# A two-block transformer kernel: seams between stages rebuilt, and scan products over all 128 rows

**Trace summary.** How to read it: one execution, slowest core, us unless ns; L and a number is a source line. 1 busy time by engine, 2 the same in 40 slices (tenths; PEclk the granted TensorE clock), 3 DMA queues, 4 the chain that set the end, 5 groups by cost and what they waited for, 6 DMA issues and landing times.

```text
span 3030.9 us, 56847 instructions
## 1 busy us (share of the span) xinstructions
PE 2950.7 (97%) x24321; PEld 2842.9 (94%) x24321; DVE 1708.5 (56%) x2588; ACT 1258.6 (42%) x1874; POOL 53.1 (2%) x102
## 2 busy tenths in 40 slices
PE   8999989999999999899999999998999999999999
PEld 8999989999999998898888888887999999999999
DVE  6467665554554445755656656664665545545444
ACT  5355444333333434544333333454444333334433
POOL 1000000000000000000000000000000000000000
PEclk9999999999999999999999999998999999999999
DMA  6665445555555555455233234443555555555554
GB/s 242 196 176 156 153 140 169 191 180 184 190 180 185 189 180 167 133 180 140 73 94 84 79 86 131 119 134 104 189 187 175 186 181 187 185 181 189 185 181 138
DMA packets 370319, 485.03 MB, mean 160 GB/s; under 512 B 12360, under 2 KB 181655, under 8 KB 370151
## 3 DMA queue, kind: packets, MB, share of 16 engines
q1 hardware_dynamic: 362752, 471.55, 49.5%
q0 software_dynamic: 4112, 7.88, 0.9%
q10 hardware_dynamic: 3302, 3.39, 0.4%
HBM read 475.76 MB, written 7.01 MB: 159 GB/s over the span
## 4 chain that ended last, share of the span: by engine, by line
PE 91%; DVE 6%; ACT 2%; issue 1%; DMA 0%; SPq 0%; ACTq 0%; DVEq 0%
PE psum L371 22%; PE psum L370 22%; PE psum L369 22%; PE psum L522 6%; PE psum L526 5%; PE psum L524 5%; PE psum L1749 3%; DVE w_lo L320 2%; ACT w_hi L311 1%; PE psum L1731 0%; DVE arena L803 0%; PE psum L2511 0%; DMA w_raw<-w_in 0%; ACT w_hi L504 0%; PE psum L350 0%
## 5 line engine op out<-in xcount | busy, mean ns | idle before, releaser
L369 PE MATMUL psum<-act_hi,w_hi 128*128 128x256 f32 (+2 forms) x5776 | 1630.5, 282 | 41.8 <-DVE w_lo L320 19.6
L370 PE MATMUL psum<-act_lo,w_hi 128*128 128x256 f32 (+2 forms) x5776 | 1636.0, 283 | 0.0
L371 PE MATMUL psum<-act_hi,w_lo 128*128 128x256 f32 (+2 forms) x5776 | 1633.7, 283 | 0.0
L320 DVE TENSOR_TENSOR w_lo<-w_raw,w_hi 128x1024 fp32r<-128x1024 f32 x728 | 859.2, 1222 | 877.0 <-ACT w_hi L311 877.0
L311 ACT ACTIVATE w_hi<-w_raw 128x1024 fp32r<-128x1024 f32 x728 | 730.9, 1051 | 1181.4 <-PE psum L371 1177.5
L369 PEld LDWEIGHTS psum<-act_hi,w_hi 128*128 128x128 f32 (+1 forms) x5776 | 1097.0, 190 | 48.0 <-DVE act_lo L894 18.8
L371 PEld LDWEIGHTS psum<-act_hi,w_lo 128*128 128x128 f32 (+1 forms) x5776 | 1098.2, 190 | 0.0
L370 PEld LDWEIGHTS psum<-act_lo,w_hi 128*128 128x128 f32 (+1 forms) x5776 | 1089.6, 189 | 0.3
L522 PE MATMUL psum<-act_hi,w_hi 128*128 128x256 f32 (+1 forms) x1280 | 392.5, 307 | 0.0
L526 PE MATMUL psum<-act_hi,w_lo 128*128 128x256 f32 (+1 forms) x1280 | 363.9, 284 | 0.0
L524 PE MATMUL psum<-act_lo,w_hi 128*128 128x256 f32 (+1 forms) x1280 | 363.7, 284 | 0.0
(11 more groups left out here) (385 smaller groups left out, 1559.5 us busy)
## 6 DMA issues: line engine op xcount, KB each, us to landing
w_raw<-w_in SPq DMA_DIRECT2D x128, 1024.0 KB, 5.7
w_raw<-w_down SPq DMA_DIRECT2D x88, 1024.0 KB, 5.1
w_raw<-w_gate_up SPq DMA_DIRECT2D x88, 1024.0 KB, 5.0
w_raw<-w_gate SPq DMA_DIRECT2D x44, 1024.0 KB, 5.2
w_raw<-w_up SPq DMA_DIRECT2D x44, 1024.0 KB, 5.2
w_raw<-w_out SPq DMA_DIRECT2D x16, 1024.0 KB, 5.2
w_raw<-w_o SPq DMA_DIRECT2D x16, 1024.0 KB, 5.0
w_raw<-w_branch_a SPq DMA_DIRECT2D x8, 1024.0 KB, 5.0
```

The lines of the kernel that those rows point to most:

```text
L320: nc.vector.tensor_tensor(w_lo[:, s % 2, 2 * h:2 * h + 2, 0:wd], w_raw[:, s % RAW, 2 * h:2 * h + 2, 0:wd], w_hi[:, s % 2, 2 * h:2 * h + 2, ...
L369: pe.matmul(dst, w1, x1, start=first, stop=False, skip_group_check=True)
L370: pe.matmul(dst, w1, x0, start=False, stop=False, skip_group_check=True)
L371: mm = pe.matmul(dst, w0, x1, start=False, stop=stop and k == UNIT_K - 1, skip_group_check=True)
```

**Timings so far.**

| what | value |
|---|---|
| median of 3 runs | 3034.46 us |
| profiled execution: its own time, its span | 3033.01 us, 3030.9 us |
| TensorE (PE) busy | 2950.7 us, 97% |
| VectorE (DVE) busy | 1708.5 us, 56% |
| ScalarE (ACT) busy | 1258.6 us, 42% |
| chain that ended last, by engine | PE 91%, DVE 6%, ACT 2% |
| scan and fox, about 1440 to 2060 us | PE and weight loads (PEld) both at 8 to 9 tenths |

**Reference program.**

```python
# block 1
mix = concat(diff_attention(...), short_conv(...)) @ w_out
x = x + rms_norm(mix, norm_mix_post)
hn = rms_norm(x, norm_ffn_pre)
f = (silu(hn @ w_gate) * (hn @ w_up)) @ w_down
x = x + rms_norm(f, norm_ffn_post)
# block 2, h = concat(meta, x)
proj = rms(h, n1) @ w_in_2                 # r, k, v, low-rank parts, fox, gates
S = S * w_t + (S a_t) b_t + v_t k_t        # RWKV state, 16 heads, computed in chunks of 128 tokens
y_t = S r_t
merged = g_a * (y_a @ w_a) + g_b * (y_b @ w_b)
h = h + merged @ w_o
h = h + (silu(gate) * up) @ w_dn           # gate, up = rms(h, n2) @ w_gu
```

**Change tried.** The split units of ffn and rkv now alternate between two sets of four PSUM banks (`by_turns`), as those of the last projections did. The sums of squares are made by two additions in place of a `tensor_reduce`, and more of the mean is summed by TensorE. The first four row tiles of the residual are scaled, added and split tile by tile (`add_first`), and the first unit of ffn and rkv goes through its tiles as each is split (`by_k`), after one wait for both halves of its `w_lo`. The load of the square-root table, the scalings by the gain and one weight split are issued earlier on ScalarE. In the last fox step, the value and weight transposes change places, side units are spread differently, and both first units of branch run behind the last output product. In the scan the products named below take all 128 rows; `state_h` holds the two heads as diagonal blocks, with zeros elsewhere. What is left out below moves semaphore counts and names.

```diff
+            pe.wait_ge(lo_ready, 2 * u + 2)
...
                 for k in range(UNIT_K):
-                    if k % 2 == 0:
-                        pe.wait_ge(lo_ready, 2 * u + k // 2 + 1)
                     pe.wait_ge(act_lo_ready, by_k + k0 + k + 1)
...
-        by_turns = [L[n] for n in ("branch", "w_o", "ffn2")]
+        by_turns = [L[n] for n in ("ffn", "rkv", "branch", "w_o", "ffn2")]
...
-                n = self.tok.stop - self.tok.start
-                nc.vector.wait_ge(group_sq, 4 * self.nth + g + 1)
-                nc.vector.tensor_reduce(self.parts[:, g, 0:n],
-                                        self.squares[:, 4 * g:4 * g + 4, 0:n].rearrange("p k t -> p t k"),
-                                        AX, ALU.add).then_inc(group_sum, 1)
+                n, v = self.tok.stop - self.tok.start, nc.vector
+                v.wait_ge(group_sq, 4 * self.nth + g + 1)
+                one, two = self.squares[:, 4 * g:4 * g + 2, 0:n], self.squares[:, 4 * g + 2:4 * g + 4, 0:n]
+                v.tensor_tensor(one, one, two, ALU.add).then_inc(group_half, 1)
+                v.wait_ge(group_half, 4 * self.nth + g + 1)
...
+            def sqrt_table(self):
+
+                nc.scalar.activation(half_a0[:, 0:1], lam[:, 7:8], ACT.Sqrt)
+
             def part(self, g):
-                nc.vector.wait_ge(post_sq, 7 * self.q + g + 1)
-                nc.vector.tensor_reduce(f_part[:, g], f_sq[:, 4 * g:4 * g + 4].rearrange("p k t -> p t k"),
-                                        AX, ALU.add).then_inc(post_part, 1)
+                v, n = nc.vector, 2 * self.q + g + 1
+                v.wait_ge(post_sq, 7 * self.q + g + 1)
+                one, two = f_sq[:, 4 * g:4 * g + 2], f_sq[:, 4 * g + 2:4 * g + 4]
+                v.tensor_tensor(one, one, two, ALU.add).then_inc(post_half, 1)
+                v.wait_ge(post_half, n)
+                v.tensor_tensor(f_part[:, g], one[:, 0], one[:, 1], ALU.add).then_inc(post_part, 1)
...
             def mean_last(self):
-                for n in range(4):
-                    nc.tensor.wait_ge(post_sq, 7 * self.q + 4 + n)
-                    mm = nc.tensor.matmul(psum[:, POST_BANK[self.q], 0:SEQ], ones[:, :], f_sq[:, 12 + n],
-                                          start=False, stop=n == 3, skip_group_check=True)
+                for k in range(8, KT):
+                    nc.tensor.wait_ge(post_sq, 7 * self.q + (3 if k < 12 else k - 8))
+                    mm = nc.tensor.matmul(psum[:, POST_BANK[self.q], 0:SEQ], ones[:, :], f_sq[:, k],
+                                          start=False, stop=k == KT - 1, skip_group_check=True)
...
+            def add_first(self):
+
+                v = nc.vector
+                v.wait_ge(post_gain, 4 * self.q + 1)
+                for k in range(5):
+                    if k < 4:
+                        v.tensor_tensor(f_gain[:, k], f_gain[:, k], rstd[:, X], ALU.mult) \
+                            .then_inc(post_scaled, 1)
+                        v.wait_ge(post_scaled, 7 * self.q + k + 1)
+                        v.tensor_tensor(res[:, k, X], res[:, k, X], f_gain[:, k], ALU.add) \
+                            .then_inc(post_added, 1)
+                    if k > 0:
+                        part_lo(self.nxt, res[:, k - 1, self.tok], k - 1, self.tok, self.gain_next(k - 1))
...
-            def act_hooks(self):
-                return {1: [lambda: self.by_gain(3)],
-                        2: [lambda: self.hi(1), lambda: self.group_square(0)],
-                        3: [lambda: self.hi(2), lambda: self.group_square(1), lambda: self.group_square(2)],
-                        4: [lambda: self.hi(3), lambda: self.group_square(3), norm_rstd(self.norm, self.tok)]}
+                for k in range(4 * g, 4 * g + 4):
+                    part_lo(self.nxt, res[:, k, self.tok], k, self.tok, self.gain_next(k))
+
+            def act_first(self):
+                self.square_last()
+                self.std()
+                unit_hi(L[self.nxt], 0, 1)
+                self.hi(0)
+
+            def act_hooks(self, rstd_at):
+                return {1: [lambda: self.by_gain(3), lambda: self.hi(1), lambda: self.group_square(0)],
+                        3: [lambda: self.hi(2), lambda: self.group_square(1)],
+                        4: [lambda: self.hi(3), lambda: self.group_square(2), lambda: self.group_square(3)],
+                        rstd_at: [norm_rstd(self.norm, self.tok)]}
 
             def dve_hooks(self):
-                return {0: [self.rstd, lambda: self.add(0), lambda: self.add(1), lambda: self.lo(0)],
-                        2: [lambda: self.add(2), lambda: self.lo(1), lambda: self.group_part(0)],
-                        3: [lambda: self.add(3), lambda: self.lo(2), lambda: self.group_part(1),
-                            lambda: self.group_part(2)],
-                        4: [lambda: self.lo(3), lambda: self.group_part(3),
-                            norm_inv(self.norm, self.tok)]}
+                return {0: [self.rstd, self.add_first],
+                        1: [lambda: self.add(1)],
+                        2: [lambda: self.lo(1), lambda: self.add(2)],
+                        3: [lambda: self.lo(2), lambda: self.group_part(0), lambda: self.add(3)],
+                        4: [lambda: self.lo(3)] + [lambda g=g: self.group_part(g) for g in (1, 2, 3)]}
...
-                        mm = pe.matmul(ps(0, q, False)[64:P, 0:64], gm[0:64, q, 64:P],
-                                       inv_s[1][0:64, q, 0:64], start=True, stop=True)
+                        mm = pe.matmul(ps(0, q, False)[:, 0:64], gm[:, q, 0:P], inv_s[1][:, q, 0:64],
+                                       start=True, stop=True)
...
-                        mm = pe.matmul(ps(1, q, False)[0:64, 0:64], inv_s[3][64:P, q, 0:64],
-                                       inv_s[0][64:P, q, 64:P], start=True, stop=True)
+                        mm = pe.matmul(ps(1, q, False)[:, 0:64], inv_s[3][:, q, :], inv_s[0][:, q, 64:P],
+                                       start=True, stop=True)
...
-                pe.matmul(psum[0:PAIR, 0, 0:RHD], gm0[:, 1], tokm[:, 2], start=True, stop=True) \
+                pe.matmul(psum[:, 0, 0:RHD], gm0.rearrange("p n t -> p (n t)"), tokm[:, 2], start=True, stop=True) \
...
-                pe.matmul(psum[0:PAIR, 1, 0:RHD], inv_m[0][0:PAIR], xs[0:PAIR, 0], start=True, stop=True) \
+                pe.matmul(psum[:, 1, 0:RHD], inv_m_all[:, 0:2].rearrange("p n t -> p (n t)"), xs[:, 0],
+                          start=True, stop=True) \
...
-                        pe.matmul(psum[:, h, 0:RHD], gm[:, 2 * h + c, 2 * P:3 * P], vtok[:, hs[h]],
-                                  start=True, stop=False)
-                    for h in range(2):
-                        mm = pe.matmul(psum[:, h, 0:RHD], ar[hs[h], 0, t], state_h[hs[h], :],
-                                       start=False, stop=True)
-                    mm.then_inc(*rp.did((f"x{c + 1}", j)))
+                        pe.matmul(psum[:, 0, hs[h]], gm[:, 2 * h + c, 2 * P:3 * P], vtok[:, hs[h]],
+                                  start=h == 0, stop=False, skip_group_check=True)
+                    pe.matmul(psum[:, 0, 0:P], ar[:, 0, t], state_h.rearrange("p h v -> p (h v)"),
+                              start=False, stop=True, skip_group_check=True) \
...
-                        mm = pe.matmul(y[h], state_h[hs[h], :], ar[hs[h], 1, t], start=False, stop=True)
+                        mm = pe.matmul(y[h], state_h[:, h], ar[:, 1, t], start=False, stop=True)
...
-                v.tensor_scalar(state_h, state, to_mid[:, 0:1], None, ALU.mult).then_inc(*D_("sh1"))
+                own = T["head_sum"].rearrange("p (h v) -> p h v", h=2)
+                both_heads = state.unsqueeze(1).broadcast_to([P, 2, RHD])
+                v.scalar_tensor_tensor(out=state_h, in0=both_heads, scalar=to_mid[:, 0:1], in1=own,
+                                       op0=ALU.mult, op1=ALU.mult).then_inc(*D_("sh1"))
...
+            weights(7)
+            values(7)
+            side()
+            for k in range(8):
+                part_hi("branch", y_src(k), k, X)
+            outs(7)
+
+            gates_sigmoid(0)
+            unit_hi(L["branch"], 0, 1)
+            for k in range(8, KT):
+                if k == KT - 1:
+                    s.wait_ge(*fa.after(("o", 7)))
+                part_hi("branch", y_src(k), k, X)
...
-                    if j == 8:
-                        side()
-                        pe.wait_ge(*fd.after(("s21", 7)))
-                        branch_first(0)
-                    else:
-                        side(3)
+                if 0 < j < 8:
+                    values(j - 1)
+                    side(3)
...
-                    branch_first(1)
+                    values(7)
+                    side(4)
+                    pe.wait_ge(*fa.after(("v", 7)))
...
-                if j < 8:
+                if j < 7:
                     side(FOX_LAST)
```

(168 more changed lines are left out.)

65 lines of the change are left out of this document (38 added, 27 removed).

**Forecast.** TensorE was taken to bound the kernel, losing mostly at three seams. Terms 9 + 4 + 7 + 8 - 5 + 3 = 26, rounded up to 29 us for smaller waits, gave 3005 us, range 2992 to 3020.

**After the run.** The kernel now needs 1.5% less time.

The changed kernel takes 2988.42 us, the median of four runs (2985.51 to 2990.34), against 3034.62 us beside it: a ratio of 0.9849, with a 95% interval from 0.9832 to 0.9866. The profiled execution has a span of 2987.1 us; TensorE is busy for 2937.4 us of it. Its idle time went from 80.2 us (3030.9 - 2950.7) to 49.7 us, so 30.5 us; the other 13 us lie inside the time in which TensorE is busy.

A forecast was written before the change was run, and what follows sets the result against it.

The forecast's parts named there:

- the forecast's three windows: Windows at w_out to ffn, down to rkv, fox to branch: TensorE idle 5.3, 10.3, 7.6 us of 40, clock 0.92, 0.87, 0.83.
- The end of fox: Fox to branch: first units of branch follow the gates' last side products, one gap replacing several; 6 to 8 us gained.
- a part of 8 us for the clock: Over the three seams: less idling of TensorE spares part of the slow clock, 6 to 10 us, summed as 8.
- The sums of squares: TensorE's 5.0 us wait for a sum of squares loses its reduction; 4 us in the sum.
- the smaller waits: Waits without a term of their own; for them the sum of 26 us was rounded up to 29 us.
- Tile-by-tile scaling and adding: Ahead of the first split tile, VectorE scales and adds one tile, not eight: 4 to 5 us at each of two seams.
- 4 us that come back later: Second and third units: VectorE must handle later tiles at TensorE's pace, so some wait returns, about 4 us lost.
- The scan: Matmul columns stay about the same, TensorE idles only 1.7 us in 40, VectorE's chain stands; 3 us gained.
- The fear that pairs of half-row products had run beside each other: In the scan without slack they would fill TensorE one after another, seams giving little: about 3044 us; chance of slower 0.05.
- The start: Waiting for both halves of a unit of split weights costs about 1 us at the start.

**Why the prediction was right in direction and too small.**

The change was forecast to take 29 us off, with 3005 us as the likeliest time, and it took 46.2 us off (3034.62 to 2988.42 us). The main cause was named rightly: TensorE's idle time at the three seams (w_out to ffn, down to rkv, fox to branch) and the low clock behind it. The largest part of the gain, 19.4 us, came from the end of fox. The sizes failed. Each seam was read from one window of 40 us, and each reaches into two. In the windows from 400 to 480, 1160 to 1240 and 2040 to 2120 us TensorE stood idle for 42.3 us, of which the forecast's three windows held 23.2 us; in the changed kernel it stands idle for 12.9 us there (the last seam now lies between 2000 and 2080 us). The time lost to a granted clock below 1.00, its shortfall times 40 us a window, went from 22.4 to 7.2 us. So about 29 us of waiting and 15 us of clock went, where the forecast had a net 16 us and 8 us. By parts:

**The end of fox: 7 us forecast, and a part of 8 us for the clock; 19.4 us measured.** This is the largest cause of the outcome: with the order of TensorE, ScalarE and VectorE at the end of fox alone put back, the kernel took 3006.26 us, a ratio of 0.9913 to the kernel before, against 0.9849. Two things failed. First, the tail was priced by one window of 40 us, from 2080 us on, and it fills two. Idle time of 5.7 and 7.6 us, and a granted clock of 0.91 and 0.83, make 13.3 us of waiting and, as 0.09 and 0.17 of 40 us, 10.4 us of clock: 23.7 us in all. In the traces the stretch from the last fox step to the end took 986.6 us before, 964.5 us after, and 985.1 us with this part put back. Second, the forecast left one gap standing where there were several, and none stands. The chain of waits of the kernel before shows what a gap was made of:

```profile
2062.40 1.90 ACT w_hi L311 x2
2064.30 0.31 ACT act_hi L747
2064.64 1.43 DVE act_lo L754 x4
2066.07 2.28 DVE w_lo L320 x2
2068.35 0.25 issue
2068.60 0.55 PE psum L369
2069.15 0.21 PE psum L370
```

TensorE waited 4.06 us of that, having no side products left (the pieces of the fox and gates projections that fill its gaps). It then ran at 0.21 us a matmul, at a granted clock of 0.50, the lower of its two levels, where it takes 0.12 us at 1.00. In the changed kernel side products stand between and behind the last fox products, and all these steps run beside them. It isn't the earlier split of branch's weights: with that split issued late again, the time stayed at 2987.12 us, a ratio of 0.9849.

**The sums of squares: 4 us forecast, up to 14.6 us measured.** With the sums alone put back as before, the kernel took 3002.28 us (some 1.6 us of that by an earlier table load that stood in their way). In the traces the stretch from the normalisation ahead of ffn to that ahead of rkv took 777.9 us before, 766.8 us after and 778.0 us with the sums put back. The step that failed priced the wait of 5.0 us, the one for a sum of squares, by its reduction, and left out the slow matmuls behind it. In the kernel before, TensorE had a mean product in its queue ahead of the last but one unit of down, and stood behind it while ScalarE split weights and squared, and VectorE reduced:

```profile
1188.98 2.00 ACT w_hi L311 x2
1190.99 0.95 ACT arena L824
1191.96 1.93 DVE arena L840
1193.93 1.10 PE psum L845 x2
1195.03 0.21 PE psum L369
```

The changed kernel issues that product one unit later, and the wait is gone with the slow matmuls after it. The shorter sum is 0.8 us of that (1.93 us against 0.68 and 0.43 us), so by the chain the product moved by one unit was worth more; the two weren't tried apart. The Trainium skill, page "VectorE: DVE Perf Modes", section "Rules for kernel authors", calls `tensor_reduce` the slowest operation of VectorE and advises to consider restructuring it on the hot path. The trace agrees as far as these two forms go: 1.93 us for one reduction, 0.68 and 0.43 us for the two additions in its place.

**The two sets of banks: no term of their own; 5.8 us measured.** They were left among the smaller waits, for which the forecast added 3 us. With one set of four PSUM banks for ffn and rkv again, TensorE waited 3.3 and 3.5 us for the first evictions of the two, and the kernel took 2994.67 us; the trace has 8.2 us more at the two seams.

**Tile-by-tile scaling and adding: 9 us forecast, less 4 us that come back later; 2.7 us measured.** TensorE's waits for the first split tile of ffn and of rkv did fall by the 9 us of the forecast, from 18.0 to 9.0 us together. But that is partly luck: with the first rows scaled and added in whole groups again they are 15.7 us, so the tiles give 6.7 us of it, and other parts of the change the rest. About half of that came back, as VectorE still has every later tile to scale, add and split: the two stretches around the seams grew by 3.4 us, and the kernel took 2990.48 us. So the forecast's 4 us for what comes back was about right, and the 9 us were too much for this cause.

What single parts cost at these two seams adds up to 25.2 us in the traces (13.6 for the sums, 8.2 for the banks, 3.4 for the tiles), more than the 17.5 us that the change gained there: taking one part out moves the waits of the others. The earlier table load and the earlier scalings by the gain had no run of their own.

**The scan: 3 us forecast, 5.8 us measured.** The forecast went by the matmul columns, which stay about the same, and by TensorE's small waits. What it left out is the change of shape between a product on part of the array and the side products around it: about 0.1 us into it and 0.1 us out, 0.48 us against 0.26 us across one small product. With the old shapes alone put back, the kernel took 2994.97 us, and seven of the eight head pairs took 392.6 us, against 384.2 to 388.6 us in seven traces with the new shapes. VectorE's scalings of the state went back with the shapes, so their share isn't split off. The Trainium skill, page "TensorEngine Tiling (Array Packing)", section "Key Properties", says that a change of the tiling mode drains TensorE. The trace fits this, at a price of about 0.1 us for each change; it doesn't show the drain itself. The fear that pairs of half-row products had run beside each other, and would now fill TensorE one by one, has one spot in its favour: the products of the scan's last join, eight in a row, take 0.82 us between side products before and 0.94 us after. The 11.7 us by which the traces before and after differ over the scan hold some luck with the clock: spells at the low level in the kernel before cost about 4.8 us in that stretch, by its windows, and 3.2 us after.

**The start: 1 us forecast as a loss; about 2 us by the trace.** With a wait for each half of the first split weights again, that wait fell from 2.5 to 0.6 us. The kernel took 2986.27 us, 2.1 us less and inside the scatter.

**What to carry to other kernels.**

Price a seam by every window that it touches, idle time and lost clock together: here 13.3 us of waits cost 19.4 us at one seam, and 7.2 us cost up to 14.6 us at another. Fill a seam by order first: keep independent products back for it, and don't queue a product whose operand is still two engines away in front of work that is ready. Where small products stand alone among full ones, give them the full shape even if the added rows are zeros; where many small ones follow each other, measure first.

**What the runs showed of the hardware that was not expected.**

The clock fell inside the scan, too, where TensorE waits little. Windows of 10 us of the kernel before and then of the kernel after:

```profile
1720.00:1730.00 10.00, 8.30 (x69) 7.17 (x66) 9.34 (x31) 2.37 (x7) 0.54 (x1) 1.00 0.14 36
1730.00:1740.00 10.00, 10.00 (x70) 9.28 (x68) 6.24 (x15) 4.69 (x14) 0.00 (x0) 0.83 0.30 84
```

```profile
1750.00:1760.00 10.00, 8.00 (x57) 6.66 (x55) 9.15 (x29) 3.00 (x8) 0.00 (x0) 0.98 0.00 0
1760.00:1770.00 10.00, 10.00 (x57) 9.13 (x58) 5.98 (x14) 3.40 (x11) 0.00 (x0) 0.67 0.41 107
```

Behind 1.7 and 2.0 us of idle time in one window, with no single wait above 1.6 us, TensorE is busy throughout the next and is granted 0.83 and 0.67 there, means of its two levels. The same idle time doesn't always bring this: in the kernel after, 1.7 us of idle time from 1700 to 1710 us are followed by a granted clock of 1.00, and in the kernel before 1.9 us from 1780 to 1790 us. The clock falls at other head pairs in other executions: with the old shapes of the scan put back it fell once, to 0.87 and 0.95 in the two windows from 1650 to 1670 us. Each kernel was traced in one execution, so where it falls can't be put down to the edits.
